# Filling products of a constant in the waits of TensorE, and router products over all 64 columns

## The chip, the cores and the metric

The kernel runs on one core of a Trainium2 chip. The metric is the device time of one execution in microseconds. Before the change it was 1673.76 us, the median of three runs (1672.4 to 1674.2). The core's engines are TensorE (PE; its weight loads are listed apart as PEld), VectorE (DVE), ScalarE (ACT), GpSimd (POOL) and SyncE (SP), which here issues the DMAs. TensorE's clock has two levels, 1.2 and 2.4 GHz; a trace gives the granted share of the upper one, so 0.50 is the lower level.

## The reference

256 tokens of width 1024 go through two layers. Each layer normalises, modulates, mixes the tokens (dilated attention and retention) and adds; then it normalises, modulates, passes a feed-forward network and adds. In layer 0 the network is dense; in layer 1 a router picks two of eight experts for each token:

```python
logits = (h @ w_router).astype(jnp.float32) + b_router.astype(jnp.float32)
top_vals, top_idx = lax.top_k(logits, TOP_K)
top_w = jax.nn.softmax(top_vals, axis=-1)
...
for e in range(N_EXPERTS):
    y = swiglu(h, w_exp_gate[e], w_exp_up[e], w_exp_down[e])
    out = out + combine[..., e:e + 1].astype(h.dtype) * y
```

## The kernel before

The 256 tokens are two tiles of 128. Every large product is made of three: weights and activations are split into a high and a low part (ScalarE rounds the high part, VectorE subtracts), and `product` (lines 886 to 888) adds high by high, high by low and low by high. Weights come in slabs of 1 MB through SyncE's queue. Each engine's program is written out by hand, in one order, and the engines meet at semaphores.

Between two stages lies a seam. TensorE ends the old stage with tile 0 first, then tile 1, so that the normalisation of tile 0 (VectorE and ScalarE) runs beside the products of tile 1. Then TensorE transposes tile 0 (`turn_tile`, eight transposes, line 943), waits until VectorE and ScalarE have taken it out of PSUM, modulated it and split it (`tr_done`, line 1444), and runs the first two slabs of the new stage on tile 0 alone: 24 products. It waits for the normalised tile 1 (`xn_ready`, line 1497), transposes it, runs the third slab on tile 0 (12 products), and then the same slabs on tile 1. There are two such seams: into layer 0's dense network (`dense_ffn`) and into layer 1's mixer.

The seam into layer 1's experts differs. After tile 0's transposes `fill(26)` runs 26 products of the identity matrix with itself; nothing reads their result. Then come tile 1's transposes, the router products of tile 0 (`logits_of`, eight products with eight columns each, line 1078), eight transposes of its modulated form back to token order (`home`, line 1086), and both again for tile 1. VectorE finds the best two experts (lines 1774 to 1788), TensorE counts ranks (lines 1301 to 1305), ScalarE copies the transposes out (line 636) and takes the exponential for the gate (line 663), VectorE finishes the routing (lines 1790 to 1807) and builds `pick`, the matrix that selects the first expert's tokens. `gather` (line 1312, sixteen products) applies it, ScalarE and VectorE split the result (lines 834 and 1814), and the experts' products start.

Of the kernel before, what the change touches and what calls it, by code (L numbers as in the profile page):

```python
# [22 lines left out]
ALU = mybir.AluOpType  # L23
# [3 lines left out]
P = 128  # L27
# [6 lines left out]
KD = D // P  # L34
# [2 lines left out]
RH, RDK, RDV = 8, 64, 128  # L37
FF = 2816
EXPERTS = 8
GF = FF // 256  # L40
IN_COLS = 7424

# [219 lines left out]
def hybrid_block_kernel(nc, x, c_cols, b_ada, stream, experts, gain_cols, post_mix, post_ffn, w_router, b_router,  # L262
                        mix_table, perm_table, out):
    with ExitStack() as ctx:
# [121 lines left out]
        def ps(i):  # L386
            return bank[i // 2][:, i % 2, :]
# [492 lines left out]
        def _(pe):  # L880
# [48 lines left out]
                    ins = pe.transpose(ps(turn_bank(step))[:, i * P:(i + 1) * P], src, ident)  # L929
                ins.then_inc(tr_psum, 1)  # L930

            def fill(n):

                for _ in range(n):
                    pe.matmul(ps(5)[:, P:2 * P], ident, ident, start=True, stop=True)

            def turn_tile(step0, t, src, freed=None):

                for i in range(2):
                    if freed is not None:  # L940
                        pe.wait_ge(tr_mod, freed + i + 1)
                    for b in range(4):
                        ins = pe.transpose(ps(turn_bank(step0 + 2 * t + i))[:, b * P:(b + 1) * P],
                                           src[:, (4 * i + b) * P:(4 * i + b + 1) * P], ident)
                    ins.then_inc(tr_psum, 1)
# [72 lines left out]
            def dense_ffn(tr):  # L1018

                def turned(k):  # L1020
                    if k in DENSE_TURN:
                        q = DENSE_TURN[k]
                        pe.wait_ge(a_ready, q + 1)
                        if k in GATES_AFTER_FFN:
                            spread_gate(*GATES_AFTER_FFN[k], bank[q % 2][:, :, 256:512])
                        turn_group(q, TILES, 0)

                for k, (kind, g, h) in enumerate(DENSE_ORDER[:PASS - SEAM]):
                    if kind == "gu" and h == 0 and g >= 2:
                        pe.wait_ge(aT_ready, g - 1)  # L1030
                    if k - 3 in GATES_AFTER_FFN:
                        i, half = GATES_AFTER_FFN[k - 3]
                        pe.wait_ge(gate_done, 2 * i + half + 1)
                    if k == 0:
                        for j, t in ((0, 0), (1, 0), (2, 0), (0, 1), (1, 1), (2, 1)):
                            _, gj, hj = DENSE_ORDER[j]
                            if (j, t) == (2, 0):
                                pe.wait_ge(xn_ready, 2 * TILES)
                                turn_tile(tr + TR_H2, 1, h_nat[:, 1, :], 4)
                            if j < 2:  # L1040
                                pe.wait_ge(tr_done, tr + TR_H2 + 2 * t + j + 1)
                            if t == 0:
                                slab_ready(FFN_M + j)
                            ins = gate_up(j, gj, hj, FFN_M, xt, [t])
                            if t == TILES - 1:
                                ins.then_inc(pe_done, 1)
                    elif k >= SEAM:
                        slab_ready(FFN_M + k)
                        if kind == "gu":
                            ins = gate_up(k, g, h, FFN_M, xt, range(TILES))  # L1050
                        else:
                            pe.wait_ge(aT_ready, g + 1)
                            for i in range(2):
                                for half in range(2):
                                    xs = [tuple(p[:, t, i * P:(i + 1) * P] for p in a_turned(g, True)) for t in range(TILES)]
                                    ins = product([ps(4 + 2 * t + half) for t in range(TILES)], xs, FFN_M + k,
                                                  i * 1024 + half * 512, 512, g == 0 and i == 0, False)
                        ins.then_inc(pe_done, 1)
                    if k >= SEAM - 1:
                        turned(k)  # L1060

                def last_group(i, t, c):
                    g = GF - SEAM + i
                    if (t, c) == (0, 0):
                        pe.wait_ge(aT_ready, g + 1)
                    return tuple(p[:, t, c * P:(c + 1) * P] for p in a_turned(g, True))

                seam_rows([(FFN_M + PASS - SEAM + i, False, i == SEAM - 1) for i in range(SEAM)], last_group, 4,
                          lambda t, i: turned(PASS - SEAM) if (t, i) == (0, 0) else None)

            def logits_of(t):

                if t == 0:
                    pe.wait_ge(in_router, 32)
                for i in range(2):
                    pe.wait_ge(tr_mod, 4 * (2 * LAYERS - 1) + 2 * t + i + 1)
                    for k in range(4 * i, 4 * i + 4):
                        ins = pe.matmul(ps(4 + t)[:, 0:EXPERTS], hT[:, k, t * P:(t + 1) * P], router_w[:, k, :],
                                        start=(k == 0), stop=(k == KD - 1))
                ins.then_inc(lg_psum, 1)  # L1080

            def home(t):

                for i in range(2):
                    for b in range(4):
                        ins = pe.transpose(ps(2 * t + i)[:, b * P:(b + 1) * P], hT[:, 4 * i + b, t * P:(t + 1) * P], ident)
                    ins.then_inc(home_psum, 1)
# [42 lines left out]
            for l in range(LAYERS):  # L1130
# [4 lines left out]
                def win(s, tiles=range(TILES)):  # L1135
                    g, h = WIN_ORDER[l][s]
                    at_turn = WIN_TURN[l][g]
                    b2, had = win_bank(l, at_turn)
                    m = WIN_M[l] + s
                    if had >= 0 and (h == 0 or g == WIN_GROUPS - 1):  # L1140
                        pe.wait_ge(ev_act, WIN_GROUPS * l + had + 1)
                        pe.wait_ge(ev_dve, WIN_GROUPS * l + had + 1)
                    if l and s < 2:
                        pe.wait_ge(tr_done, tr + TR_H + 2 * tiles[0] + s + 1)
                    slab_ready(m)
                    if g < QK_GROUPS:

                        for kk in range(4):
                            ins = qk_product(g, 4 * h + kk, m, b2)
                    elif g < WIN_GROUPS - 1:  # L1150
                        for kk in range(4):
                            k = 4 * h + kk
                            ins = product([ps(2 * b2 + t) for t in tiles], [xt(t, k) for t in tiles], m,
                                          kk * 512, 512, k == 0, k == KD - 1)
                    else:
                        for k in range(KD):
                            ins = product([ps(2 * b2 + t)[:, 0:256] for t in range(TILES)],
                                          [xt(t, k) for t in range(TILES)], m, k * 256, 256, k == 0, k == KD - 1)
                    if tiles[-1] == TILES - 1:
                        ins.then_inc(pe_done, 1)  # L1160
# [58 lines left out]
                if l:  # L1219
                    pe.wait_ge(xn_ready, 2 * TILES * l + 1)  # L1220
                    turn_tile(tr + TR_H, 0, xn_mix[:, 0, :])
                    for s in range(2):
                        win(s, [0])
                    pe.wait_ge(xn_ready, 2 * TILES * l + 2)
                    turn_tile(tr + TR_H, 1, xn_mix[:, 1, :])
                    win(2, [0])
# [61 lines left out]
                if l == 0:  # L1288
                    dense_ffn(tr)
                else:  # L1290
                    fill(26)
                    pe.wait_ge(xn_ready, 2 * TILES * LAYERS)
                    turn_tile(tr + TR_H2, 1, h_nat[:, 1, :], 4 * (2 * l + 1))
                    logits_of(0)
                    home(0)
                    logits_of(1)
                    home(1)

            pe.wait_ge(route_ready, 1)
            member = [route[:, t, 0, 0:EXPERTS] for t in range(TILES)]  # L1300
# [15 lines left out]
            def scatter(first=False):  # L1316

                for t in range(TILES):
# [5 lines left out]
                        ins = pe.matmul(o, to, y_lo[:, c], start=False, stop=True, skip_group_check=True)  # L1324
                    ins.then_inc(back_psum, 1)

            pe.wait_ge(routed, 1)
            pe.wait_ge(home_done, 4)
            pe.wait_ge(pick_ready, 2)
# [62 lines left out]
        def _(dve):  # L1392
# [378 lines left out]

            for t in range(TILES):
                dve.wait_ge(lg_psum, t + 1)
                link(dve.tensor_tensor(logits[:, t, :], ps(4 + t)[:, 0:EXPERTS], router_b[:, :], ALU.add))
                link(dve.max(best[:, t, :], logits[:, t, :]))
                link(dve.max_index(best_i[:, t, :], best[:, t, :], logits[:, t, :]))
            link(dve.tensor_copy(best_f[:, :, :], best_i[:, :, :]))
# [117 lines left out]
```

## Time and profile before

| | |
|---|---|
| median of three runs | 1673.76 us |
| profiled execution, its own time | 1672.78 us |
| its span, first to last instruction | 1670.9 us |
| mean granted clock of TensorE | 0.988 |
| TensorE busy | 1613.1 us, 97% |
| VectorE, ScalarE, GpSimd busy | 75%, 56%, 7% |
| DMA | 451.00 MB, mean 270 GB/s |

The profiled execution's time is 1.9 us over its span. A busy TensorE may still run at the lower level of its clock; the windows view gives the granted clock of a stretch. In a timeline row the bracket at the end is the engine's idle time before the row and what ended it. The chain of waits lists the work that ended last, one step after the other.

### The profile page before, as it was taken

How to read it: one execution, taken by the hardware profiler on the slowest of the kernel's cores; microseconds unless marked ns; L12 is line 12 of the kernel's file. 1: busy time of each engine (PE TensorE's matmuls, PEld its weight loads, DVE VectorE, ACT ScalarE, POOL GpSimd, SP SyncE). 2: the span in 40 equal slices, each digit the busy share in tenths (PEclk: the TensorE clock that was granted, in tenths of full speed). 3: DMA queues.
4: the chain of work that ended last, by engine and by line, in shares of the span. 5: the costliest groups of instructions: out<-in, count | busy, mean ns of one | idle time of the engine just before them, and what ended most of it. 6: DMA issues, size and time to landing. Idle time of an engine off the chain costs nothing.

```text
span 1670.9 us, 20636 instructions
## 1 busy us (share of the span) xinstructions
PE 1613.1 (97%) x7853; PEld 1345.4 (81%) x7854; DVE 1257.2 (75%) x1305; ACT 936.4 (56%) x926; POOL 117.5 (7%) x103
## 2 busy tenths in 40 slices
PE   7999997999999999999989999999999999999997
PEld 6888876888879888877878888888888888878885
DVE  6688767878668666667868889888898888854454
ACT  2354564433443545646767767677776777743433
POOL 0053110110002521100000000000000000000000
PEclk9999999999999999998999999999999999999999
DMA  9876547798439544366988989899898989954510
GB/s 388 335 276 229 192 151 300 285 349 322 153 118 364 187 152 151 126 264 244 371 307 310 377 320 370 333 354 374 316 372 318 365 334 358 374 201 177 195 57 27
DMA packets 64203, 451.00 MB, mean 270 GB/s; under 512 B 8305, under 2 KB 8433, under 8 KB 9969
## 3 DMA queue, kind: packets, MB, share of 16 engines
q1 hardware_dynamic: 64112, 449.85, 70.9%
q8 instruction: 50, 0.82, 0.2%
q14 instruction: 41, 0.33, 0.1%
HBM read 448.78 MB, written 1.05 MB: 269 GB/s over the span
## 4 chain that ended last, share of the span: by engine, by line
PE 91%; DVE 5%; ACT 2%; issue 1%; DMA 0%; SPq 0%; DVEq 0%; ACTq 0%
PE ps L886 26%; PE ps L888 26%; PE ps L887 26%; PE ps L1125 3%; DVE w_lo L1403 2%; PE ps L991 2%; ACT w_hi L589 1%; PE ps L1312 1%; PE ps L929 1%; PE ps L1103 1%; PE ps L1104 1%; PE ps L1101 1%; PE ps L1177 1%; PE ps L1323 0%; PE ps L1166 0%
## 5 line engine op out<-in xcount | busy, mean ns | idle before, releaser
L1403 DVE TENSOR_TENSOR w_lo<-raw_a,w_hi 128x2048 fp32r<-128x2048 f32 x180 | 413.6, 2304 | 136.4 <-ACT w_hi L589 128.5
L1403 DVE TENSOR_TENSOR w_lo<-raw_b,w_hi 128x2048 fp32r<-128x2048 f32 x189 | 432.4, 2291 | 86.6 <-ACT w_hi L589 85.2
L589 ACT ACTIVATE w_hi<-raw_a 128x2048 fp32r<-128x2048 f32 x180 | 343.4, 1912 | 126.9 <-PE ps L888 81.2
L589 ACT ACTIVATE w_hi<-raw_b 128x2048 fp32r<-128x2048 f32 x189 | 361.7, 1914 | 66.9 <-PE ps L888 66.9
L886 PE MATMUL ps<-w_hi,xt_hi 128*128 128x512 f32 (+1 forms) x864 | 342.4, 396 | 7.5 <-DVE xt_lo L1444 5.9
L888 PE MATMUL ps<-w_hi,xt_lo 128*128 128x512 f32 (+1 forms) x864 | 335.5, 388 | 0.0
L887 PE MATMUL ps<-w_lo,xt_hi 128*128 128x512 f32 (+1 forms) x864 | 335.3, 388 | 0.0
L886 PE MATMUL ps<-w_hi,xg_hi 128*128 128x512 f32 x632 | 255.0, 403 | 4.0 <-DVE xg_lo L1814 4.0
L888 PE MATMUL ps<-w_hi,xg_lo 128*128 128x512 f32 x632 | 248.3, 393 | 3.7 <-issue 3.7
L887 PE MATMUL ps<-w_lo,xg_hi 128*128 128x512 f32 x632 | 246.8, 390 | 0.0
L886 PEld LDWEIGHTS ps<-w_hi,xt_hi 128*128 128x128 f32 x864 | 164.0, 190 | 41.2 <-DVE xt_lo L1444 6.8
L888 PEld LDWEIGHTS ps<-w_hi,xt_lo 128*128 128x128 f32 x864 | 163.5, 189 | 33.9
L887 PEld LDWEIGHTS ps<-w_lo,xt_hi 128*128 128x128 f32 x864 | 163.9, 190 | 30.9
L886 PE MATMUL ps<-w_hi,aT_hi 128*128 128x512 f32 x468 | 182.9, 391 | 3.7 <-DVE aT_lo L1555 3.7
L888 PE MATMUL ps<-w_hi,aT_lo 128*128 128x512 f32 x468 | 182.4, 390 | 0.0
L887 PE MATMUL ps<-w_lo,aT_hi 128*128 128x512 f32 x468 | 182.3, 389 | 0.0
L886 PEld LDWEIGHTS ps<-w_hi,xg_hi 128*128 128x128 f32 x632 | 119.2, 189 | 30.3 <-issue 6.2
L888 PEld LDWEIGHTS ps<-w_hi,xg_lo 128*128 128x128 f32 x632 | 118.9, 188 | 26.5
L887 PEld LDWEIGHTS ps<-w_lo,xg_hi 128*128 128x128 f32 x632 | 119.6, 189 | 23.1
L689 ACT ACTIVATE aT_hi<-ps 128x256 fp32r<-128x256 f32 (+1 forms) x97 | 41.5, 428 | 153.3 <-PE ps L991 153.3
L886 PEld LDWEIGHTS ps<-w_hi,aT_hi 128*128 128x128 f32 x468 | 87.9, 188 | 22.9 <-DVE w_lo L1403 3.3
L680 ACT ACTIVATE h_tmp<-ps 128x256 f32<-128x256 f32 (+1 forms) x99 | 42.7, 431 | 108.0 <-PE ps L888 107.9
(235 smaller groups left out, 1613.4 us busy)
## 6 DMA issues: line engine op xcount, KB each, us to landing
raw_b<-in_experts_dram SPq DMA_DIRECT2D x168, 1024.0 KB, 4.9
raw_a<-in_stream_dram SPq DMA_DIRECT2D x118, 1024.0 KB, 5.9
raw_a<-in_experts_dram SPq DMA_DIRECT2D x98, 1024.0 KB, 4.8
raw_b<-in_stream_dram SPq DMA_DIRECT2D x33, 1024.0 KB, 7.2
start_w<-in_stream_dram SPq DMA_DIRECT2D x6, 1024.0 KB, 16.1
table<-in_mix_table_dram SPq DMA_DIRECT2D x2, 576.0 KB, 8.0
X<-in_x_dram SPq DMA_DIRECT2D x1, 1024.0 KB, 6.9
G<-in_post_mix_dram SPq DMA_DIRECT2D x2, 512.0 KB, 6.2
```

The source lines that it names most:

```text
L589: act.activation(w_hi[:, at % SPLIT_SLOTS, :], raw(j), ACT.Copy).then_inc(hi_done, 1)
L680: act.activation(act_s[:, 0:tiles, :], v, ACT.Silu).then_inc(s_ready, 1)
L689: act.activation(hi[:, 0:tiles, :], v, ACT.Copy).then_inc(aT_hi_ready, 1)
L886: pe.matmul(o, xh, whi, start=first, stop=False, skip_group_check=skip)
L887: pe.matmul(o, xh, wlo, start=False, stop=False, skip_group_check=skip)
L888: ins = pe.matmul(o, xl, whi, start=False, stop=last, skip_group_check=skip)
L929: ins = pe.transpose(ps(turn_bank(step))[:, i * P:(i + 1) * P], src, ident)
L991: ins = pe.transpose(group_psum(q, tiles)[:, t, i * P:(i + 1) * P], act_m[:, t, i * P:(i + 1) * P], ident)
L1101: pe.matmul(o, wh, xt_hi[:, k, :], start=(k == 0 and b % 2 == 0), stop=False, skip_group_check=True)
L1103: pe.matmul(o, wh, xt_lo[:, k, :], start=False, stop=False, skip_group_check=True)
L1125: ins = pe.matmul(o, start_slab(m)[:, c:c + P], x_cols[:, k, :], start=(k == 0 and b % 2 == 0), stop=(k == KD - 1), skip_group_check=True)
L1403: dve.tensor_tensor(w_lo[:, a, :], raw(j), w_hi[:, a, :].bitcast(F32), ALU.subtract).then_inc(lo_done, 1)
```

## The change

`fill` gets the PSUM bank as an argument, and is called at more places. In both seams with a tile-0 wait there are eleven filling products between tile 0's transposes and its first product, and three between its 24 products and the wait for tile 1. In the expert seam the 26 become 29, three come after the last `home`, and nine between the rank products and the gather.

A router product's moving operand was one chunk's eight columns; it is now the router's whole row of 8 x 8 = 64 columns. The output is shifted by eight columns from chunk to chunk so that the eight wanted columns of all chunks add up in columns 56 to 63 of the sum, which VectorE reads instead of 0 to 7. The other columns hold sums that nothing reads.

```diff
-            def fill(n):
+            def fill(n, at=5):
...
-                    pe.matmul(ps(5)[:, P:2 * P], ident, ident, start=True, stop=True)
+                    pe.matmul(ps(at)[:, P:2 * P], ident, ident, start=True, stop=True)
...
+                            if (j, t) == (0, 0):
+                                fill(11)
                             if (j, t) == (2, 0):
+                                fill(3)
                                 pe.wait_ge(xn_ready, 2 * TILES)
...
-                        ins = pe.matmul(ps(4 + t)[:, 0:EXPERTS], hT[:, k, t * P:(t + 1) * P], router_w[:, k, :],
-                                        start=(k == 0), stop=(k == KD - 1))
+                        at = (KD - 1 - k) * EXPERTS
+                        ins = pe.matmul(ps(4 + t)[:, at:at + KD * EXPERTS], hT[:, k, t * P:(t + 1) * P],
+                                        router_w[:, :, :].rearrange("p k e -> p (k e)"),
+                                        start=(k == 0), stop=(k == KD - 1), skip_group_check=True)
...
                     turn_tile(tr + TR_H, 0, xn_mix[:, 0, :])
+                    fill(11, 3)
                     for s in range(2):
                         win(s, [0])
+                    fill(3, 3)
                     pe.wait_ge(xn_ready, 2 * TILES * l + 2)
...
-                    fill(26)
+                    fill(29)
...
                     logits_of(1)
                     home(1)
+                    fill(3, 7)
...
+            fill(9, 7)
             pe.wait_ge(routed, 1)
             pe.wait_ge(home_done, 4)
             pe.wait_ge(pick_ready, 2)
             gather(0, 1)
```

TensorE's order at the expert seam before; `h_nat` is the normalised tile, `y_sum` its modulated form, `perm` the identity:

```order
L935 MATMUL ps<-perm 128x128 x26
L943 MATMUL ps<-perm,h_nat 128x128 x8
L1078 MATMUL ps<-router_w,y_sum 128x8 x8
L1086 MATMUL ps<-perm,y_sum 128x128 x8
L1078 MATMUL ps<-router_w,y_sum 128x8 x8
L1086 MATMUL ps<-perm,y_sum 128x128 x8
L1301 MATMUL ps<-route,perm 128x8
...
L1305 MATMUL ps<-route,perm 1x8
L1312 MATMUL ps<-pick,h_nat 128x128 x16
```

and of the changed kernel, whose line numbers are a few higher:

```order
L936 MATMUL ps<-perm 128x128 x29
L944 MATMUL ps<-perm,h_nat 128x128 x8
L1083 MATMUL ps<-router_w,y_sum 128x64 x8
L1092 MATMUL ps<-perm,y_sum 128x128 x8
L1083 MATMUL ps<-router_w,y_sum 128x64 x8
L1092 MATMUL ps<-perm,y_sum 128x128 x8
L936 MATMUL ps<-perm 128x128 x3
L1310 MATMUL ps<-route,perm 128x8
...
L1314 MATMUL ps<-route,perm 1x8
L936 MATMUL ps<-perm 128x128 x9
L1321 MATMUL ps<-pick,h_nat 128x128 x16
```

Nothing is reordered: the fillers (line 936) stand between what followed each other directly, and the router products are wider. In the seam into the dense network TensorE's order was

```order
L943 MATMUL ps<-perm,h_nat 128x128 x8
L886 MATMUL ps<-w_hi,xt_hi 128x512
...
L888 MATMUL ps<-w_hi,xt_lo 128x512
L943 MATMUL ps<-perm,h_nat 128x128 x8
L886 MATMUL ps<-w_hi,xt_hi 128x512
```

and is now

```order
L944 MATMUL ps<-perm,h_nat 128x128 x8
L936 MATMUL ps<-perm 128x128 x11
L887 MATMUL ps<-w_hi,xt_hi 128x512
...
L889 MATMUL ps<-w_hi,xt_lo 128x512
L936 MATMUL ps<-perm 128x128 x3
L944 MATMUL ps<-perm,h_nat 128x128 x8
```

The left-out rows are the 24 products of tile 0, the same in both. The seam into layer 1's mixer changes in the same way. No other engine's order changes, and no wait is added.

## Rows read from the trace of the kernel before

**Rows 1.** Parts 1 and 4 of the page: TensorE's busy time; chain by engine.
```profile
PE 1613.1 (97%) x7853; PEld 1345.4 (81%) x7854; DVE 1257.2 (75%) x1305; ACT 936.4 (56%) x926; POOL 117.5 (7%) x103
...
PE 91%; DVE 5%; ACT 2%; issue 1%; DMA 0%; SPq 0%; DVEq 0%; ACTq 0%
```

**Rows 2.** Windows view of TensorE: stretch, length, PE busy, granted clock, DMA, GB/s.
```profile
279.40:282.29 2.89, 0.00 (x0) 1.00 1.01 428
290.84:294.24 3.40, 2.76 (x11) 0.50 1.01 422
478.56:485.40 6.84, 5.98 (x14) 0.50 0.00 0
751.64:761.88 10.24, 8.44 (x44) 0.50 0.41 171
```

**Rows 3.** Timeline of TensorE, seam into the dense network: start, us, what, idle before.
```profile
282.29 0.51 PE L886 MATMUL ps<-w_hi,xt_hi 128*128 128x512 f32 x1 [2.90 <-DVE xt_lo L1444]
...
288.03 0.39 PE L888 MATMUL ps<-w_hi,xt_lo 128*128 128x512 f32 x1
291.48 1.97 PE L943 MATMUL ps<-perm,h_nat 128*128 128x128 f32 x8 [3.06 <-DVE h_nat L1497]
...
296.49 0.39 PE L886 MATMUL ps<-w_hi,xt_hi 128*128 128x512 f32 x1
```

**Rows 4.** Timeline of TensorE and ScalarE, seam into layer 1's mixer.
```profile
479.42 0.80 PE L886 MATMUL ps<-w_hi,xt_hi 128*128 128x512 f32 x1 [2.90 <-DVE xt_lo L1444]
...
485.10 1.06 ACT L613 ACTIVATE y_sum<-X 128x1024 f32<-128x1024 f32 x1 [2.85 <-DVE X L1493]
...
488.61 1.09 PE L943 MATMUL ps<-perm,nat 128*128 128x128 f32 x8 [0.63 <-DVE nat L1497]
...
492.61 0.50 PE L886 MATMUL ps<-w_hi,xt_hi 128*128 128x512 f32 x1 [0.15 <-DVE xt_lo L1444]
```

**Rows 5.** Chain of waits through the expert seam: start, us, what.
```profile
747.85 1.69 PE ps L1078 x16
749.54 0.93 PE ps L1086 x8
750.46 2.04 PE ps L1078 x16
752.50 1.81 PE ps L1086 x8
754.33 0.60 ACT h_nat L636
...
755.06 0.18 DVE gate L1790
...
756.09 0.18 DVE route L1797
...
756.70 0.61 DVE pick L1807 x2
757.31 0.14 issue
757.45 5.93 PE ps L1312 x32
763.40 0.60 ACT xg_hi L834
...
765.19 0.47 PE ps L886
```

**Rows 6.** Timeline of the expert seam.
```profile
739.90 5.97 PE L935 MATMUL ps<-perm 128*128 128x128 f32 x52
...
746.76 1.09 PE L943 MATMUL ps<-perm,h_nat 128*128 128x128 f32 x8 [0.88 <-DVE h_nat L1497]
...
753.79 0.17 DVE L1788 TENSOR_TENSOR route<-one_hot 128x16 f32<-128x16 f32 x1
...
754.09 0.53 PE L1301 MATMUL ps<-route,perm 128*128 128x8 f32 x2
...
755.45 0.20 PE L1305 MATMUL ps<-route,perm 128*1 128x8 f32 x2
```

**Rows 7.** Waits of ScalarE from 770 to 1660 us: for what, us, times, longest.
```profile
ACT w_hi L589 <- PE ps L888: 77.7, 75, 7.5
```

More of the change, by code:

```diff
@@ L39 @@
 EXPERTS = 8
+LOGITS = slice((KD - 1) * EXPERTS, KD * EXPERTS)
 GF = FF // 256
@@ L1773, in _ @@
                 dve.wait_ge(lg_psum, t + 1)
-                link(dve.tensor_tensor(logits[:, t, :], ps(4 + t)[:, 0:EXPERTS], router_b[:, :], ALU.add))
+                link(dve.tensor_tensor(logits[:, t, :], ps(4 + t)[:, LOGITS], router_b[:, :], ALU.add))
                 link(dve.max(best[:, t, :], logits[:, t, :]))
```

## The prediction

> **What bounds the kernel now.** I read the page first: TensorE is busy 97% of the span and makes up 91% of the chain that ended last [rows 1]. So time can only come from TensorE's few idle microseconds or from stretches in which it is busy and slow. The windows view shows those: in three of the stretches that the change touches the granted clock is 0.50, the lower of the two levels: 3.40 us in the seam into the dense network, 6.84 us in the seam into layer 1, 10.24 us in the expert seam [rows 2]. Then I read the timeline of each seam for what TensorE did before the clock fell and for what it waits, and the chain of waits through the expert seam.
>
> A filling product has the price of the 26 that are there: 52 records in 5.97 us, 0.23 us each, at the upper level [rows 6]. The sum is made against the profiled execution's 1672.78 us.
>
> **Expert seam.** The clock fell at 751.64, after products of eight columns and transposes, and came back at 761.88, 4.4 us into the gather [rows 2, 5]. If the wider router products and the fillers keep it up, the steps are these.
> - The router products of tile 1 take 2.04 us where those of tile 0, at the upper level, took 1.69; the transposes behind them 1.81 against 0.93 [rows 5]. So their end comes 0.35 + 0.88 = 1.23 us earlier. Products of 64 columns stand in no row; the bounds are the eight-column product (1.69 / 8 = 0.21 us) and the filler of 128 columns (0.23), so eight cost between nothing and 0.15 us more. I take nothing, and keep 0.15 for the range.
> - The chain goes through ScalarE's last copy (754.33), the gate (755.06) and `pick` (756.70) to the gather (757.45) [rows 5]. Copy and gate move by 1.23 less about 0.05, since the two copies are then back to back: 1.18. VectorE must first be over `route` (753.79 to 753.96 [rows 6]); that moves by 0.35, to 753.61, and the gate to 753.88, so it is no bound. The gather is released at 757.45 - 1.18 = 756.27.
> - `fill(3)` ends at 750.46 + 1.69 + 0.93 + 0.69 = 753.77, while the rank products can start at 754.09 - 0.35 = 753.74: hidden, with nothing to spare. The rank products took 1.56 us at the lower level, from 754.09 to 755.65 [rows 6]; half of that is 0.8. They end near 754.6, before VectorE asks for them (756.09 - 1.18 = 754.91 [rows 5]).
> - `fill(9)` is 9 x 0.23 = 2.07 us from there, to 756.7. That overshoots the release by 0.45 us: the gather starts at 756.72, which is 0.73 us earlier than before.
> - The gather's sixteen products are of the filler's shape: 16 x 0.23 = 3.68 us for 5.93 [rows 5, 6], 2.25 less. What follows (split, first expert product at 765.19) has fixed durations.
> - The three more fillers ahead of tile 1 take 0.69 us out of an idle of 0.88 [rows 6]: hidden, for nothing. If tile 1 came 0.2 us sooner they would cost.
> Sum: 0.73 + 2.25 = 2.98, say 3.0 us.
>
> Behind it the experts must keep the lead. ScalarE's wait for a weight slot is on TensorE (75 times, 77.7 us), and its list from 770 to 1660 us has no row in which a transfer ends the wait [rows 7], so all that follows moves up with the first product.
>
> **The two seams with a tile-0 wait.** Eleven fillers are 2.53 us, in waits of 2.90 [rows 3, 4]: hidden by 0.4 us. What do they buy? In the seam into layer 1 the clock was down from 478.56 to 485.40 [rows 2], and 15 of the 24 products ran slowly. Yet TensorE then still waited 0.63 us for tile 1 [rows 4]. That tile hangs on VectorE and ScalarE (ScalarE's sum of squares at 485.10 waits for VectorE [rows 4]), not on these products. So at full speed the 24 products end earlier and the wait grows: with the dense seam's 6.13 us (282.29 to 288.42 [rows 3]) they end at 485.55, `fill(3)` at 486.2, and TensorE idles 2.4 us up to 488.61. The gain is nothing. In the dense seam the clock stayed up through the first wait [rows 2] and fell in the second, of 3.06 us [rows 3]; `fill(3)` cuts that to 2.4 too.
>
> What a fall in the second wait costs: from tile 1's transposes to the first product on tile 1 it is 291.48 to 296.49 = 5.01 us with the clock down for the first 2.8 us, and 488.61 to 492.61 = 4.00 with it up [rows 3, 4]. That is 1.0 us. At worst it stays down for all twelve products between: at 6.13 / 24 = 0.255 each they take 3.07 us, at the lower level 0.95 times as much again (the factor of the transposes, 1.81 / 0.93 = 1.95 [rows 5]), which is 2.9, less the 0.15 us that TensorE waits there anyway [rows 4]: 2.7 us.
>
> Whether the clock falls in 2.4 us of idle no row shows: 2.90 us kept it at 279.40 and lost it at 478.56 [rows 2 to 4], and 0.63 and 0.88 kept it [rows 4, 6]. I take a half for each seam. So one of two falls, as it was before (the dense one), and the two seams come out even: 0 us, with -1.0 if neither falls and +1.0 if both do.
>
> **Forecast.** 1672.78 - 3.0 = 1669.8 us. That execution lies 0.98 us below the median of the runs shown, and where the clock falls differs between executions, so I give back a little: 1670.0. Its own range is 1668.5 to 1671.6.
>
> **The rivals.**
> - *Everything is given back.* In the 10.24 us all steps halve, 5.1 us, 1667.7. For it: transposes go from 0.93 to 1.81, a factor near 2 [rows 5]. Against it: the gate, `pick` and the 1.8 us before the gather are VectorE's, and the layer 1 seam lost nothing in 6.84 us. The Trainium skill has this as a rule ("TensorE: Matmul & The Clock Gate", section Terms: the penalty is the throttled time multiplied by the share of clock withheld); by it the sum would be 5.1 us, and this trace agrees only where TensorE's own work is the chain.
> - *Slower: the fillers run at the lower level.* If 64 columns, with sixteen transposes among them, do not hold the clock, it falls near 751.6 as before. A filler then costs 0.23 x 1.95 = 0.45. `fill(3)` puts the rank products off from 754.09 to 755.4, and their end to 757.0; `fill(9)` lasts until 761.0, 3.6 us past the old release. If the clock comes back at 761.9 as before, the gather ends near 765.1 for 763.4: +1.7, 1674.5. If it comes back only behind the gather (16 x 0.45 = 7.2, to 768.2), +4.8, 1677.6. It decides from the point where the fillers outlast the wait, four of them at the lower level (1.80 us). For it: the clock was lost in exactly this mix. Against it: fillers of 128 columns held it up to 746 and the router products now have half as many. The Trainium skill speaks for it ("TensorE: Matmul & The Clock Gate", Part 4: the full clock does not engage for transposes); no row here shows transposes alone for long.
> - *Both second waits lose the clock, and for longer.* 1672.78 - 3.0 - 1.0 = 1668.8 with none; two at 1.0 to 2.7 us give 1670.8 to 1674.2, middle 1672.5.
> - *No change.* A transfer or the scheduling of the experts eats the lead: 1672.8. Against it stands [rows 7].
>
> **How the numbers follow.** Forecast 0.62, all given back 0.10, fillers at the lower level 0.12, both waits for longer 0.10, no change 0.06. About 0.2% is what a measurement can tell from no change: below 1670.4 is faster, above 1677.1 slower, against the median 1673.76. Of the forecast's 0.62 about two thirds lie below 1670.4, which is 0.40; with the 0.10 of all given back that is 0.50 for faster. Slower has the upper end of the second rival, 0.04. The rest, 0.46, is no change that can be told. For the range I cut at 1667.7 and 1673.8, which leaves out most of the second rival and tails of the others.
>
> **What would show it.** Right: a granted clock of 1.00 from 746 to the gather's end, router products of tile 1 in 1.7 us, a gather of 3.7 us, and little or no idle before the gather, because `fill(9)` ends last. The first product on tile 0 in both other seams still follows `xt_lo`, and an idle of about 2.4 us is left before tile 1's transposes, in some of which the clock falls. Wrong: a clock of 0.50 between 750 and 762, a gather near 6 us, or a first tile-0 product that starts behind a filler.

## The result, and the profile after

The changed kernel took 1665.59 us (median of 7 runs, 1664.21 to 1670.01), the kernel before beside it 1673.4 us (7 runs, 1670.2 to 1674.2). The ratio is 0.9961 with a 95% interval of 0.9948 to 0.9974. A repeat gave 1665.15 us and 0.9965 (0.9953 to 0.9977). The time lies below the predicted range of 1667.7 to 1673.8 us.

The page of the changed kernel, with the lines that answer [rows 1]; the first is the span with the number of instructions, which was 20636 before, and the third the queue that brings the engines' code (packets, MB, share):

```profile
span 1663.2 us, 20808 instructions
PE 1613.5 (97%) x7939; PEld 1346.9 (81%) x7940; DVE 1256.9 (76%) x1305; ACT 936.4 (56%) x926; POOL 117.3 (7%) x103
...
q8 instruction: 51, 0.84, 0.2%
...
PE 89%; DVE 5%; ACT 2%; DMA 1%; issue 1%; SPq 0%; DVEq 0%; ACTq 0%
```

TensorE has 172 instructions more and the same busy time, although 86 product records came in, since most of the time at the lower level is gone. The windows view of TensorE (stretch, length, busy, granted clock, DMA, GB/s) answers [rows 2]: both seams up to tile 1, the products behind it, the expert seam, the second expert's entry.

```profile
275.00:290.00 15.00, 12.21 (x69) 1.00 1.01 424
290.50:296.00 5.50, 5.36 (x27) 1.00 0.63 264
476.00:486.60 10.60, 7.78 (x40) 1.00 0.29 92
486.70:492.00 5.30, 5.30 (x21) 0.68 0.99 356
745.88:759.64 13.76, 13.74 (x122) 1.00 0.67 276
860.00:868.00 8.00, 5.42 (x32) 1.00 0.54 190
```

The chain through the expert seam, against [rows 5]:

```profile
746.97 1.73 PE ps L1083 x16
748.70 0.88 PE ps L1092 x8
749.58 1.73 PE ps L1083 x16
751.31 0.88 PE ps L1092 x8
752.19 0.67 PE ps L936 x6
...
753.84 2.21 PE ps L936 x18
756.05 3.59 PE ps L1321 x32
...
759.66 0.60 ACT xg_hi L835
...
760.29 0.70 DVE xg_lo L1824
760.99 1.30 issue
762.28 0.47 PE ps L887
```

Up to the transposes of tile 1 (745.88 for 746.76 us) 0.88 us had been won: 1.25 because the clock fell at 253 us before and not after, where nothing is changed, less 0.37 from the other differences, the two tile seams among them. That is chance: in the trace of the repeat the lead at this place is -0.29 us. At the first expert product it was 2.91 us (762.28 for 765.19), so the seam gave 2.03. But at the end it is 7.75 us. The missing 4.8 us appear in one place, the entry to the second expert's code. There the timeline of TensorE before was (idle time and its releaser in brackets):

```profile
862.86 1.95 PE L1312 MATMUL ps<-pick,h_nat 128*128 128x128 f32 x16
866.93 0.49 PE L886 MATMUL ps<-w_hi,xg_hi 128*128 128x512 f32 x1 [2.12 <-DVE xg_lo L1814]
867.26 0.39 PE L887 MATMUL ps<-w_lo,xg_hi 128*128 128x512 f32 x1
871.31 0.59 PE L888 MATMUL ps<-w_hi,xg_lo 128*128 128x512 f32 x1 [3.66 <-issue]
871.70 0.63 PE L886 MATMUL ps<-w_hi,xg_hi 128*128 128x512 f32 x1
```

and in the changed kernel

```profile
859.94 1.95 PE L1321 MATMUL ps<-pick,h_nat 128*128 128x128 f32 x16
864.47 0.49 PE L887 MATMUL ps<-w_hi,xg_hi 128*128 128x512 f32 x1 [2.58 <-issue]
864.80 0.40 PE L888 MATMUL ps<-w_lo,xg_hi 128*128 128x512 f32 x1
865.03 0.40 PE L889 MATMUL ps<-w_hi,xg_lo 128*128 128x512 f32 x1
865.27 0.39 PE L887 MATMUL ps<-w_hi,xg_hi 128*128 128x512 f32 x1
```

Before, TensorE did two products and then stood for 3.66 us in front of a product whose data it had: no engine and no transfer ended that wait ("issue"). Then the clock was down, with a mean of 0.51 from 867.5 to 874.5 us:

```profile
867.50:874.50 7.00, 3.34 (x9) 0.51 0.60 231
```

After, the second wait is not there, and the clock stayed up. The first product came 2.46 us earlier than before (0.45 of the 2.91 went into a longer wait ahead of it); the missing wait gives 3.66 us, and the products behind it at the upper level another 1.6, which makes the 7.75. The change does nothing at this place; no filler stands within 100 us of it. The wait is gone from the trace of the repeat too, but there the clock fell at the first products behind the entry, and the place gave 3.44 us for 4.84:

```profile
865.00:869.00 4.00, 3.67 (x10) 0.57 0.48 199
```

### The profile page after: what moved, and what is told of

It is laid out like the page before. It is cut to its first block, busy times and chain, and to the rows that moved or that the text cites. A ratio compares the mean times of both kernels' runs of the same rounds, so it can differ in the third digit from the quotient of the medians.

```text
span 1663.2 us, 20808 instructions
## 1 busy us (share of the span) xinstructions
PE 1613.5 (97%) x7939; PEld 1346.9 (81%) x7940; DVE 1256.9 (76%) x1305; ACT 936.4 (56%) x926; POOL 117.3 (7%) x103
## 4 chain that ended last, share of the span: by engine, by line
PE 89%; DVE 5%; ACT 2%; DMA 1%; issue 1%; SPq 0%; DVEq 0%; ACTq 0%
PE ps L887 25%; PE ps L889 25%; PE ps L888 25%; PE ps L1131 3%; DVE w_lo L1413 2%; PE ps L992 2%; ACT w_hi L590 1%; DMA raw_a<-in_stream_dram 1%; PE ps L1321 1%; PE ps L930 1%; PE ps L1110 1%; PE ps L1109 1%; PE ps L1107 1%; PE ps L1183 1%; PE ps L1332 0%
```

## The experiments

Two theories were put against each other. One: the 172 added instructions shift all code behind them, and the wait of 3.66 us depends on where the second expert's code lies. Two: the 4.8 us come from the lead itself, by another meeting of transfers and engines.

### Shifted code alone

TensorE's program gets waits in its start stage that have long been fulfilled, and nothing else. `pad16` and `pad172` do it to the kernel before, with 16 and 172 instructions more, `after84` to the changed kernel, which makes 172 + 84 = 256. The edit, in the form for 16 (two waits in the source are one instruction in the trace):

```diff
                     if k % 4 == 3:
                         ins.then_inc(pe_done, 1)
+                    for _ in range(2 * (0 + (START_ROUNDS.index((k, g)) < 16))):
+                        pe.wait_ge(in_c, 16)
```

> The kernel before, with sixteen more instructions in TensorE's program (waits on a semaphore that has long been reached, spread over the start stage). No product is added. Layout theory: in the trace of before, TensorE stood still for 3.66 us two products behind the branch into the second expert, because the branch's target lies a few instructions ahead of the end of a fetched 16 KB block of code; sixteen instructions move it past that end, the idle of 3.66 us and the fall of the clock behind it go, and the time is about 4.9 us below before (near 1668.6 against 1673.4). Rival, timing: the fetch was late because it met weight transfers at that moment; sixteen waits change nothing, the idle stays and the time is within 1 us of before.

> The kernel before with 172 more instructions of the same kind, as many as the change adds to TensorE's program (43 filling products of four instructions), and no product. Layout theory: like the changed kernel no idle behind the branch, time about 4.9 us below before (1668.6). Rival, timing: within 1 us of before, with the idle of 3.66 us.

> The changed kernel with 84 more such instructions, so that with its 172 the code is shifted by 256 instructions, one block of 16 KB. Layout theory: the branch's target is again where it was in the kernel before, the idle of about 3.7 us comes back, and the time is about 4.9 us above the changed kernel: 1670.5 for 1665.6. Rival, timing: no idle there, 1665.6 within 1 us.

`pad16` took 1669.52 us where the kernel before took 1673.83 (35 runs beside all three); ratio 0.9975 (0.9964 to 0.9987). `pad172`: 1669.09 us, 0.9970 (0.9958 to 0.9981). `after84`: 1673.18 us, 0.9997 (0.9986 to 1.0008). So sixteen waits that wait for nothing make the kernel 4 us faster, and 84 of them take from the changed kernel all that it had won. The timeline of `pad16` at the second expert, then that of `after84`:

```profile
867.05 0.50 PE L886 MATMUL ps<-w_hi,xg_hi 128*128 128x512 f32 x1 [2.11 <-DVE xg_lo L1816]
867.38 0.40 PE L887 MATMUL ps<-w_lo,xg_hi 128*128 128x512 f32 x1
867.61 0.51 PE L888 MATMUL ps<-w_hi,xg_lo 128*128 128x512 f32 x1
867.92 0.63 PE L886 MATMUL ps<-w_hi,xg_hi 128*128 128x512 f32 x1
```

```profile
864.17 0.50 PE L887 MATMUL ps<-w_hi,xg_hi 128*128 128x512 f32 x1 [2.11 <-DVE xg_lo L1826]
864.51 0.39 PE L888 MATMUL ps<-w_lo,xg_hi 128*128 128x512 f32 x1
868.98 0.59 PE L889 MATMUL ps<-w_hi,xg_lo 128*128 128x512 f32 x1 [4.08 <-issue]
869.37 0.63 PE L887 MATMUL ps<-w_hi,xg_hi 128*128 128x512 f32 x1
```

In the trace of `pad16` the first two products stand 0.12 us behind their place of before, and the third 3.70 us ahead of it: the wait, by itself. The lead theory falls with this. The clock still fell there in `pad16` (mean 0.57 from 867.5 to 871.5 us), as it did before. So the place holds two things. The wait hangs on the shift. The fall of the clock behind it differs from trace to trace: of the ten traces without the wait, here and below, it came in six, which are 2.2 to 3.8 us shorter at this place than the kernel before, and stayed away in four, which are 4.8 to 5.3 us shorter.

### Where in a piece of code

The instruction queue q8 moves packets of 16,384 bytes at this place. The Trainium skill (Runtime: NRT & Kernel Launch, section Instruction fetch mechanics) says that code comes in blocks of 16 KiB, which are 256 instructions, and that a taken branch to a block that is not there has to wait for its transfer; the traces agree, with a branch of 3.3 to 3.8 us in the rows below and a stall that is back after a shift of 256. If that is it, a shift of 240 leaves sixteen more instructions in the piece before the stall.

```diff
                         ins.then_inc(pe_done, 1)
+                    for _ in range(2 * (2 + (START_ROUNDS.index((k, g)) < 20))):
+                        pe.wait_ge(in_c, 16)
```

> The changed kernel with 68 waits that are already satisfied in the start stage, 240 instructions more than the kernel before. Theory of the code pieces (an expert's entry stalls when few instructions are left in the piece of 16,384 bytes, 256 instructions, that the branch has to fetch): 240 leaves 16 instructions more than 256 did before the stall, which are four to eight more products at 0.23 us, so TensorE starts four to eight products later into the stall than after84 (which had two) and the idle is 0.9 to 1.9 us shorter than its 4.08: 2.2 to 3.2 us; the time lies 1.5 to 3 us over the changed kernel's. Rival (position matters in another way, or the stall is tied to the exact layout of the kernel before and its shift by 256): no second idle, time as the changed kernel's within 1 us.

`after68` took 1671.98 us, ratio 0.9998 (0.9989 to 1.0008), 6.8 us over the changed kernel's 1665.15 beside it. Its timeline, in which ten products now run ahead of the stall:

```profile
867.19 0.50 PE L887 MATMUL ps<-w_hi,xg_hi 128*128 128x512 f32 x1 [2.44 <-DVE xg_lo L1826]
...
869.34 0.39 PE L887 MATMUL ps<-w_hi,xg_hi 128*128 128x512 f32 x1
871.63 0.39 PE L888 MATMUL ps<-w_lo,xg_hi 128*128 128x512 f32 x1 [1.90 <-issue]
```

Eight products more for sixteen instructions, and 1.90 us for 4.08. That is the stall that the theory asks for, a little shorter than its 2.2. The median rose by more than the 1.5 to 3 us expected. Its profiled execution (1673.77 us) lost 3.1 us to the changed kernel's (1665.03) ahead of 275 us, with clock falls at 228 and 255 us, 3.5 us at the second expert, and 2.3 us behind the last expert product. Whether the edit has a part in the first and the last is not shown. The records of the branch and of the code packets in five traces, in us:

```
kernel    instr. more   branch, took    1st packet   2nd packet   products ahead   stall
before          0      863.31  3.35       864.24       868.87            2          3.66
after84       256      860.58  3.33       861.58       866.32            2          4.08
after68       240      863.29  3.63       864.28       868.91           10          1.90
pad16          16      863.47  3.31       864.40       869.01            -          none
after         172      860.39  3.81       861.45       866.08            -          none
```

The second packet comes 4.6 to 4.7 us behind the first in all five, and the stalled product 2.4 to 2.7 us behind the second. What differs is how many products there are to do until then. The other eight traces fit: all are moved by 172 or, counted past 256, by 52 or 172, and none has the second wait. That these packets are TensorE's is inferred from their place behind its branch; the trace does not name the engine.

### The parts of the change at one place of the code

`tile_fills` has only the fourteen fillers of each of the two seams with a tile-0 wait, `expert_seam` only the expert seam's part, `eight_cols` all fillers with the old eight-column products, `cols_no_fill` everything but the fillers added in the expert seam. Where fillers are missing, waits in the start stage make up the 172 instructions, so that the code lies as in the changed kernel. The edits against it:

```diff
# tile_fills and cols_no_fill
-                    fill(29)
+                    fill(26)
-                    fill(3, 7)
-            fill(9, 7)
# tile_fills and eight_cols
-                        ins = pe.matmul(ps(4 + t)[:, at:at + KD * EXPERTS], hT[:, k, t * P:(t + 1) * P],
-                                        router_w[:, :, :].rearrange("p k e -> p (k e)"),
...
+                        ins = pe.matmul(ps(4 + t)[:, 0:EXPERTS], hT[:, k, t * P:(t + 1) * P], router_w[:, k, :],
...
# expert_seam
-                                fill(11)
...
-                                fill(3)
...
-                    fill(11, 3)
...
-                    fill(3, 3)
```

> Only the eleven and three fillers of the two seams with a tile-0 wait; the expert seam as before (26 fillers, eight columns). 60 instructions are added so that the code is shifted by 172 as in the changed kernel. The prediction's step for these seams gives 0 us with -1.0 to +1.0, so by the layout theory about 1668.6 (4.9 us below before, from the layout alone), in the trace the clock at 1.00 in both first waits, about 2.4 us idle ahead of tile 1's transposes, and the clock lost there in some executions. If instead the fillers give the gain that the prediction missed, the time is nearer 1667 and the clock stays up in both seams. By the timing rival 1673.4 within 1 us.

> Only the expert seam's part of the change (64 columns, 29 fillers, three and nine more); no fillers in the two seams with a tile-0 wait; 112 instructions added so that the code is shifted by 172 as in the changed kernel. Against the kernel before with 172 added instructions (1669.1): the prediction's term is 3.0 us, so 1666.1; read from the changed kernel's trace the term is 2.0 to 2.1 us (the code of the first expert arrives 3.5 us after TensorE's branch and is late next), so 1667.0. If the fillers of the other seams were what gained, 1669.

> The changed kernel with router products of eight columns as before, all fillers kept; same number of instructions. Rival of the prediction (fillers at the lower level): the clock falls between 749 and 752, fill(3) and fill(9) run at 0.45 us each, the gather begins near 760 and the time is 3 to 6 us above the changed kernel's 1665.6. Rival: the fillers alone hold the clock, and the time is that of the changed kernel within 1 us.

> The changed kernel with 64 columns but without the three, three and nine added fillers of the expert seam (26 as before); 60 instructions added, so the code lies as in the changed kernel. If the 64 columns alone hold the clock through the routing, the gather starts at its release, about 0.5 us sooner than behind nine fillers, and the time is the changed kernel's or up to 0.5 us less. If the clock falls in the idle of about 1.5 us before the gather, the gather takes up to 5.9 us instead of 3.6 and the time is up to 2 us above it.

Measured: `tile_fills` 1670.9 us, 0.9980 (0.9968 to 0.9992); `expert_seam` 1666.59, 0.9960 (0.9948 to 0.9973); `eight_cols` 1671.14, 0.9992 (0.9981 to 1.0004); `cols_no_fill` 1669.73, 0.9984 (0.9973 to 0.9995). The kernel before took 1673.83 us beside the first and 1672.33 beside the other three.

The fillers of the tile seams win nothing: 1670.9 against `pad172`'s 1669.09 us. The expert seam's part, on top of the shift, is worth about 0.1% (0.9960 against 0.9970, each to its own runs of the kernel before, with intervals that overlap). The traces tell it better. From tile 1's transposes to the first expert product it is 18.43 us in the kernel before, 18.19 in `pad172`, 16.40 in the changed kernel, 16.23 in `expert_seam`, 17.04 in `cols_no_fill` and 20.95 in `eight_cols`. So this part brings 2.0 us in both pairs.

`eight_cols` shows that the wider products are needed. Its clock fell during tile 1's router products, and the fillers, now at the lower level, put the gather off (windows view, then timeline):

```profile
750.20:761.80 11.60, 11.60 (x65) 0.56 0.43 176
```

```profile
749.65 2.33 PE L1082 MATMUL ps<-router_w,y_sum 128*128 128x8 f32 x16
...
756.26 4.21 PE L936 MATMUL ps<-perm 128*128 128x128 f32 x18
760.26 4.13 PE L1319 MATMUL ps<-pick,h_nat 128*128 128x128 f32 x32
767.06 0.47 PE L887 MATMUL ps<-w_hi,xg_hi 128*128 128x512 f32 x1 [2.67 <-issue]
```

The gather starts at 760.26 us for 755.88, and the seam is 2.5 us longer than in the kernel before: the slower rival of the prediction (1.7 to 4.8), happening to another kernel. It is not one trace alone: the clock fell by 752 us in all five traces with eight columns, and in none of the eight with 64 before the rank products were done. In `cols_no_fill` the wide products held the clock through the routing, and it fell in the wait for `pick`:

```profile
749.00:756.40 7.40, 6.76 (x62) 1.00 1.01 418
756.80:763.70 6.90, 5.52 (x26) 0.51 0.11 46
```

```profile
758.18 6.38 PE L1322 MATMUL ps<-pick,h_nat 128*128 128x128 f32 x32 [1.55 <-DVE pick L1817]
765.70 0.47 PE L887 MATMUL ps<-w_hi,xg_hi 128*128 128x512 f32 x1 [1.13 <-issue]
```

Its gather ended 2.1 us later than the changed kernel's, counted from the transposes. Yet at the first expert product only 0.64 us of this are left, as the wait in front of it shrinks from 2.66 to 1.13 us. So much are the added fillers worth in the seam on top of the wide products, which alone give the rest, 1.4 us. The 4 us between the medians of the two kernels are more than that; in the trace 2.8 of them arose ahead of the seam, with clock falls at 228 and 255 us that the changed kernel's trace does not have.

### A version with all waits filled

`better` has twelve fillers instead of three ahead of tile 1 in both seams, seven instead of nine ahead of the gather, and nine in the mixing waits of each layer. `better120` is the same with 120 more instructions by waits in the start stage, so that its code lies as in the changed kernel (308 + 120 = 172 + 256).

```diff
-                                fill(3)
+                                fill(12)
...
-                    fill(3, 3)
+                    fill(12, 3)
...
                 for s in range(4):
+                    if s % 2 == 0:
+                        fill(3 if s else 6)
...
-            fill(9, 7)
+            fill(7, 7)
```

> The changed kernel with twelve fillers instead of three ahead of tile 1 in both seams (2.8 us into an idle of 3.06), seven instead of nine before the gather, and six and three in the two waits of the stage that mixes attention and retention, in both layers; its code is shifted by 308 instructions, 52 past one block, so no second fetch wait. If the second wait's fall of the clock costs 1.0 us in about half of the executions of each seam, as the prediction has it, the median falls by 1 to 2 us against the changed kernel (1663.6 to 1664.6), and the executions lie closer together; the lower level shows nowhere between 250 and 870 us. If a filler outlasts a wait, the first product behind it starts late by its 0.23 us and the gain is less.

> The changed kernel with twelve instead of three fillers before tile 1 in both seams, seven instead of nine before the gather, nine more fillers in the mixing waits of each layer, and 120 satisfied waits in the start stage, so that its code lies as in the changed kernel modulo 256 instructions. If the earlier form of it lost its lead of 2 us only to where the experts' code lay: 1663.0 to 1664.5 us, 1 to 2.5 us under the changed kernel. If the lead is taken back at the experts' entry because their code arrives no earlier (the branch is what is late next): within 0.7 us of the changed kernel.

> The changed kernel once more, beside the next two on one chip. Every theory: about 1665.6 us and a ratio of 0.996 to the kernel before; in the profile no second idle behind the branch into the second expert's code.

`better`: 1668.38 us, 0.9978 (0.9967 to 0.9988). `better120`: 1666.3 us, 0.9966 (0.9954 to 0.9978), beside 1665.15 us and 0.9965 for the changed kernel again (`after_again`). Both missed the gain that was expected. The clock of `better` stayed up over both tile seams, and it came to tile 1's transposes in the expert seam 1.6 us ahead of the changed kernel, although the fall at 713 us had only given way to one at 685, in an earlier wait without fillers. It lost the lead at the two entries (windows, timeline):

```profile
470.00:500.00 30.00, 28.69 (x154) 1.00 0.50 175
...
760.00:764.00 4.00, 3.40 (x9) 0.57 0.34 123
866.00:870.00 4.00, 4.00 (x12) 0.57 0.42 160
```

```profile
760.60 0.76 PE L887 MATMUL ps<-w_hi,xg_hi 128*128 128x512 f32 x1 [3.00 <-issue]
```

TensorE arrived earlier and waited longer for the expert's code, 3.00 us for 2.66, and in that wait the clock fell. In `better120` it fell at the first entry as well, and a lead over the changed kernel of 1.0 us at the gather's end had become a loss of 0.9 by 790 us. No version beat the changed kernel.

## Why the prediction was wrong

**The step that failed** is "so all that follows moves up with the first product". It rested on ScalarE's waits for TensorE and for transfers [rows 7] and costed the added instructions by their run time alone. They also move the code behind them, and there the kernel before had a stall of 3.66 us and a clock fall; without them 4.84 us more were won (3.44 in the trace of the repeat). It stood on the page of before, as an idle time without a releaser:

```profile
L888 PE MATMUL ps<-w_hi,xg_lo 128*128 128x512 f32 x632 | 248.3, 393 | 3.7 <-issue 3.7
```

The sum for the profiled execution now closes: 1672.78 - 0.88 (up to the expert seam, by chance) - 2.03 (the seam) - 4.84 (the second entry) = 1665.03 us, which is the time of the profiled execution after. By medians, 4.7 of the 7.8 us are the shift (`pad172`) and 2.0 the seam; about 1 us is left, no more than the 1.2 us by which the two traces of the changed kernel differ ahead of the expert seam.

**Expert seam: 3.0 predicted, 2.03 measured.** Counted from tile 1's transposes, the parts up to the gather came out as predicted. The wide router products took 1.73 us (1.69 plus 0 to 0.15 was given), `home` 0.88. `pick` was 1.17 us earlier (1.18). `fill(9)` took 2.21 us for 2.07 and overshot the release by 0.67 for 0.45. The gather took 3.59 for 3.68. At the gather's end 2.86 us were won (2.98). The mis-sized term is "what follows (split, first expert product) has fixed durations": from the gather's end to the first product it was 1.81 us and is now 2.64. ScalarE's and VectorE's split did keep their times, 0.60 and 0.70 us. But TensorE's branch into the expert's code ran from 761.46 to 765.03 us before and from 758.60 to 762.12 after, and the first product came 0.16 us behind its end both times. The branch was already what came last before, by 0.46 us of "issue" in the chain, where it is now 1.30. And the program comes to it only 1.98 us earlier, counted from the transposes, not 2.86 as the gather's end.

**The two tile seams: 0 us predicted, with -1.0 to +1.0.** The mechanism was right in its steps. The first wait is now 0.44 us and keeps the clock:

```profile
477.51 0.50 PE L887 MATMUL ps<-w_hi,xt_hi 128*128 128x512 f32 x1 [0.44 <-DVE xt_lo L1454]
...
486.70 1.09 PE L944 MATMUL ps<-perm,nat 128*128 128x128 f32 x8 [2.38 <-DVE nat L1507]
```

The second wait is the 2.4 us of the working. In this execution the clock fell in one of the two, as forecast, though not by even chances: over the seven profiled kernels with `fill(3)` it fell in the layer 1 seam in all seven and in the dense seam in one. Layer 1 lost 1.2 us that way (1.0 was given). The dense seam won 0.9 where the clock held, since without fillers the longer wait there (3.04 to 3.08 us) lost it in all four traces, and lost 0.3 where it fell. One reading was off without harm: in layer 1 before, 14 of the 24 products ran slowly ([rows 2]), not 15. By medians the fillers of these seams are worth nothing or less; the runs do not tell which of the two.

**The rivals.** The fillers did not run at the lower level, since 64 columns held the clock; `eight_cols` shows what would have come without them. "Everything is given back" named a time of 1667.7, near the measured one, but for a reason that did not hold: the expert seam gave 2.0, not 5.1 us. A fifth case was missing, that the code's place changes what a later branch costs, in either direction: 4.84 us here, more than the change's own gain. With the code 256 instructions on, as in `after84`, this same change measures 0.9997: the forecast of 3.0 us would have been missed on the other side, for even before the second entry the change gave 2 us and not 3, and 1.1 of the lead went there (a stall of 4.08 for 3.66 us, and a clock that was down for more products).

What stays open: why the second packet of code comes 4.6 us behind the first, and why the same idle of 2.4 us loses the clock in one seam and mostly not in the other.

## What to carry to other kernels

An edit that adds or removes instructions ahead of a branch is two edits: what they do, and how far the code behind is moved. Before a gain of a few microseconds is credited to the first, measure the second alone, with the same number of instructions that do nothing, and look in the page for idle time whose releaser is "issue". When a chain behind an edit is called fixed, ask of every engine in it when its program gets there, not only when its data does.

## What the runs showed of the hardware

- TensorE's branch into the code of the first and of the second expert took 3.3 to 3.8 us in all traces but one. It took 4.80 us at the second expert of `better`, where a further code packet was under way beside it.
- Behind such a branch the engine stood still a second time, for up to 4.08 us, at shifts of 0, 240 and 256 instructions, and not at 16 or 172. Sixteen instructions decided it. That the entered code then lies near the end of its packet is inferred from these shifts.
- An idle of 2.4 us ahead of tile 1 lost the clock in 8 of 14 cases (7 of them in one seam), one of 0.36 to 0.41 us, in `better` and `better120`, in none of four.
- Router products of eight columns between transposes lost the clock in five traces of five; with 64 columns, eight of which took 1.73 us for 1.69, it held through the routing in eight of eight.
